# One named table set for exponential and logarithm on ScalarE, in the gates and the second layer's mixer

**Profile.** One profiled execution on the slowest core, in us unless ns is written; L12 is line 12 of the kernel. 1 busy time (PEld: TensorE's weight loads), 2 busy tenths in 40 slices (PEclk: granted clock), 3 DMA queues, 4 the chain that ended last, 5 costly groups with the idle time before them and its releaser, 6 DMA issues.

```text
span 2167.6 us, 30224 instructions
## 1 busy us (share of the span) xinstructions
PE 2091.3 (96%) x10504; PEld 1705.3 (79%) x10504; DVE 1566.6 (72%) x2095; ACT 1251.7 (58%) x1624; POOL 17.8 (1%) x31
## 2 busy tenths in 40 slices
PE   7999998899999999999898999999999999999998
PEld 6687657759997768998656888888888888888887
DVE  6256535686664765553358989899898989989897
ACT  2221226644444364443346878788787878878786
POOL 0000000000000000001000000000000000000000
PEclk9999999999999999999999999999999999999999
DMA  9667644236553316553316999999899999989995
GB/s 309 167 232 258 242 175 150 93 100 213 178 200 98 106 58 212 179 186 114 117 59 219 372 338 361 364 334 376 322 381 331 363 345 356 379 320 381 330 363 211
DMA packets 272062, 536.14 MB, mean 247 GB/s; under 512 B 29156, under 2 KB 80877, under 8 KB 271725
## 3 DMA queue, kind: packets, MB, share of 16 engines
q1 hardware_dynamic: 266061, 527.54, 68.4%
q10 hardware_dynamic: 5072, 4.36, 0.8%
q0 software_dynamic: 848, 3.15, 0.4%
HBM read 531.87 MB, written 3.14 MB: 247 GB/s over the span
## 4 chain that ended last, share of the span: by engine, by line
PE 90%; DVE 5%; ACT 2%; DMA 1%; issue 1%; ACTq 0%; DVEq 0%; SPq 0%
PE sum L1523 12%; PE bank L719 9%; PE bank L1505 9%; PE bank L1507 9%; PE bank L1506 9%; PE sum L1164 6%; PE sum L781 6%; PE bank L1181 3%; PE bank L1183 3%; PE bank L1182 3%; PE bank L1457 1%; PE bank L735 1%; PE sum L1271 1%; PE bank L1491 1%; DMA relrow<-arena 1%
## 5 line engine op out<-in xcount | busy, mean ns | idle before, releaser
L2916 DVE TENSOR_TENSOR x_lo<-ring,x_hi 128x1024 fp32r<-128x1024 f32 x672 | 784.6, 1221 | 72.1 <-ACT x_hi L2065 47.2
L2065 ACT ACTIVATE x_hi<-ring 128x1024 fp32r<-128x1024 f32 x648 | 672.7, 1060 | 150.3 <-PE bank L1507 86.1
L1505 PE MATMUL bank<-x_hi,hg_hi 128*128 128x512 f32 x896 | 354.4, 396 | 1.2 <-DVE xtr L2874 1.2
L1507 PE MATMUL bank<-x_hi,hg_lo 128*128 128x512 f32 x896 | 349.5, 390 | 0.0
L1506 PE MATMUL bank<-x_lo,hg_hi 128*128 128x512 f32 x896 | 348.9, 389 | 0.0
L2273 DVE TENSOR_TENSOR w_lo<-ring,w_hi 128x1024 fp32r<-128x1024 f32 x130 | 158.0, 1225 | 114.7 <-ACT w_hi L1875 112.9
L719 PE MATMUL bank<-hT,ring 128*128 128x256 f32 x1024 | 231.2, 387 | 2.3 <-DVE hT L2160 2.3
L719 PEld LDWEIGHTS bank<-hT,ring 128*128 128x128 f32 x1024 | 198.5, 195 | 35.1 <-issue 7.5
L1875 ACT ACTIVATE w_hi<-ring 128x1024 fp32r<-128x1024 f32 x130 | 136.9, 1060 | 147.5 <-PE bank L1183 76.3
L1507 PEld LDWEIGHTS bank<-x_hi,hg_lo 128*128 128x128 f32 x896 | 168.1, 188 | 35.8
L1505 PEld LDWEIGHTS bank<-x_hi,hg_hi 128*128 128x128 f32 x896 | 168.4, 188 | 35.0 <-DVE xtr L2874 1.4
(11 more groups left out here) (481 smaller groups left out, 2844.5 us busy)
## 6 DMA issues: line engine op xcount, KB each, us to landing
ring<-in_sw_we_gate SPq DMA_DIRECT2D x114, 1024.0 KB, 6.8
ring<-in_sw_we_up SPq DMA_DIRECT2D x112, 1024.0 KB, 6.7
ring<-in_sw_we_down SPq DMA_DIRECT2D x112, 1024.0 KB, 6.9
ring<-in_w_in SPq DMA_DIRECT2D x36, 1024.0 KB, 7.5
ring<-in_w_ff SPq DMA_DIRECT2D x32, 1024.0 KB, 5.3
ring<-in_ada_w SPq DMA_DIRECT2D x24, 1024.0 KB, 7.2
ring<-in_w_out SPq DMA_DIRECT2D x12, 1024.0 KB, 7.3
ring<-in_cv_w_gate SPq DMA_DIRECT2D x11, 1024.0 KB, 5.1
```

What stands on the lines that cost most here:

```text
L1505: mm(ps[b][:, :], hg_hi[:, k, :], hi[:, cols], start=(k == 0), stop=False)
L1507: last = mm(ps[b][:, :], hg_lo[:, k, :], hi[:, cols], start=False, stop=(k == KC - 1))
L2065: go(f(x_hi[:, hp % MSLOTS, :], ring[:, s, lo:lo + PIECE // 2], ACT.Copy), c.sig("hi_ready", hp))
L2916: v.tensor_tensor(x_lo[:, hp % MSLOTS, :], ring[:, s, lo:lo + PIECE // 2], x_hi[:, hp % MSLOTS, :].bitcast(F32), ALU.subtract).then_inc(c. ...
```

**Timings so far.**

| what | value |
|---|---|
| median of 3 runs | 2167.21 us |
| lowest and highest | 2163.68 and 2168.63 us |
| span of the profiled execution | 2167.6 us |
| TensorE matmuls busy | 2091.3 us (96%) |
| VectorE busy | 1566.6 us (72%) |
| ScalarE busy | 1251.7 us (58%) |
| chain that ended last | PE 90%, DVE 5%, ACT 2%, DMA 1%, issue 1% |

**Task.**

```python
# block 1, gates of the mLSTM
log_f = jax.nn.log_sigmoid(f_pre)              # f_pre: 4 heads x 256 tokens

# block 2, stick-breaking attention, 8 heads of 64, query blocks of 128
z = einsum("bhqd,bhkd->bhqk", qb, kb) * scale
causal = s_idx[None, :] < t_idx[:, None]
log_beta = jax.nn.log_sigmoid(z)
log_1m = jnp.where(causal, jax.nn.log_sigmoid(-z), 0.0)
suffix = lax.cumsum(log_1m, axis=3, reverse=True) - log_1m
a = jnp.where(causal, jnp.exp(log_beta + suffix), 0.0)
out = einsum("bhqk,bhkd->bhqd", a, vb)

# block 2, differential attention, 4 heads
w = p[:, :, 0] - lam * p[:, :, 1]              # p: softmax; lam from exp(lambda_q . lambda_k)
```

**Patch.** Two instructions are added, each of which loads the table set `natural_log_exp_and_others` by its name: one ahead of the gates' Abs, one ahead of the lambda exponent in the mixer. Nothing else in the source changes; other table loads are placed by the compiler.

```diff
             act.dma_start(rw[:, :, :], A["sw_router_3"][0].rearrange("(k p) n -> p k n", p=P)).then_inc(c.sem("rw_in"), 16)
 
+            act.preload_act_table_set("natural_log_exp_and_others")
             act.wait_ge(*c.at("gates_in"))
             do(f(lg[:, :, 0:4], gl[:, :, 4:8], ACT.Abs))
             do(f(lg[:, :, 4:8], lg[:, :, 0:4], ACT.Exp, scale=-1.0))
```

**Predicted.** Matrix products, not ScalarE, were taken to bound the kernel, with 90% of the chain of waits. Loads of 3.8 us plus 1.8 us of clock gave 5.6 us, so 2161.6 us, 8 times in 10 between 2157.5 and 2166.0 us.

**After the run.** About level: a run takes 0.26% less time than it did.

The changed kernel takes 2163.59 us (median of 13 runs, 2159.37 to 2166.39); the kernel before, run beside it, takes 2168.63 us (13 runs, 2163.68 to 2175.22). The ratio is 0.9974, with a 95% interval of 0.9965 to 0.9983: 0.26% faster, which is worth 5.6 us (the two medians by themselves differ by 5.04 us). The profiled execution has a span of 2159.7 us.

What follows compares the result with a forecast made beforehand.

Steps and rivals of the forecast that it cites:

- three loads of 1.28 us: Second layer's mixer: of eight loads removed, three count on the chain of waits, 3 x 1.28 = 3.8 us.
- 1.8 us of clock at the second wait: TensorE's work after 416.6 us: 5.4 us at granted clock 0.50 would take 2.7 us; two thirds counted, 1.8 us.
- The gates: One table load goes there, but 64 matmuls cover that stretch for 14.01 us, so nothing is counted.
- What goes: Mixer: four loads ahead of Ln, three of the stick's Exp, one in the softplus, 10.3 us of ScalarE; gates: one.
- The rival that automatic loads would stay beside the named ones: Strongest way to not faster: 2.6 us more on ScalarE, half showing, 2168.5 us; no chance of its own given.
- The load at 372.43 us: Mixer: lies on the chain; without it TensorE starts the first stick sums 1.28 us sooner.
- The loads near 391 and 395 us: Mixer: hold back halves of the weights and the third pair's logs; one of the two counted, 1.28 us.
- The load at 408.10 us: Mixer: lies on the chain in full, so its removal counts 1.28 us.
- A shorter wait may also keep TensorE's clock: Mixer, before 416.6 us: TensorE idles 3.5 of 6.6 us, then runs at the lower clock; 1.8 us counted.
- TensorE as full from 380 us on: Mixer: TensorE is full from 380 to 402 us and ScalarE waits on it for its next buffers.

**Why the forecast total came out, and which of its steps did not.**

**Main cause.** The kernel became 0.26% faster (ratio 0.9974, 0.9965 to 0.9983, worth 5.6 us), and what got shorter is the second layer's mixer, where eight table loads are gone: TensorE waits less there, and behind one of its waits its clock no longer falls. Two waits of TensorE matter: the first stands ahead of the first stick sums, the second ahead of the third pair's output. The stage meant here runs from ScalarE's weight copy ahead of the first softplus to the first exponential of the differential heads. In one trace of each kernel it fell from 72.63 to 67.06 us. Of these 5.57 us, 3.00 us are shorter waits (the two kernels compared with TensorE kept busy by extra matmuls in both waits: 68.57 against 65.57 us). 1.53 us are the upper clock level kept behind the first wait: up to the weight copy that begins the chain into the second wait the gain is 4.53 us (40.62 to 36.09 us), 3.00 us of it waits. The last 1.04 us are a shorter low-clock stretch behind the second wait; that the change caused these is not shown.

**Size and direction.** Forecast were 5.6 us and 2161.6 us; measured were a ratio worth 5.6 us and 2163.59 us, beside a kernel before that ran at 2168.63 rather than 2167.21 us. The total was right, but in part by luck. The forecast added three loads of 1.28 us and 1.8 us of clock at the second wait. The stage shows 1.13, 1.87 and 0.00 us for the loads, 1.53 us of clock at the first wait, which was not counted, and at most 1.04 us at the second. What was counted too high and what was left out cancelled.

**The gates, forecast at nothing because TensorE's matmuls cover that stretch: nothing was measured.** With the named load in the gates alone the ratio was 1.0001 (0.9990 to 1.0013).

**What goes: right.** Eight loads went in the mixer and one in the gates. The rival that automatic loads would stay beside the named ones did not happen; one load is left between 340 and 440 us.

**The load at 372.43 us, ahead of the first softplus's Ln, forecast to let TensorE start 1.28 us sooner: right in mechanism, 1.13 us in size.** The next weight copy now waits 0.18 us for TensorE; the chain of the kernel before had given this load 1.09 us.

**The loads near 391 and 395 us, ahead of the first stick exponential and the third softplus's Ln, forecast as one load of the two: undersized.** Waits gave 3.00 us in all; less 1.13 us for the first, 1.87 us stay. Three other loads put back into the changed kernel cost nothing (stage 67.07 against 67.06 us). So the 1.87 us belong to these two and the two of the second softplus, which no run told apart.

**The load at 408.10 us, ahead of the fourth softplus's Ln, "on the chain in full": this step failed.** It was forecast at 1.28 us and gave nothing. With it and the loads of the second and third stick exponential put back into the changed kernel, the weight copy behind it did not move (36.10 us from the stage's start, 36.09 us without them; one execution). That copy needs a buffer from TensorE as well as a free ScalarE. In the kernel before TensorE began its next half at 410.08 us and ScalarE the copy at 410.36 us; in the changed kernel, where the copy visibly waits for TensorE, the two are again 0.28 us apart (404.45 and 404.73 us). So the buffer came free just when the load and its Ln were done, and the chain named ScalarE by a hair.

**"A shorter wait may also keep TensorE's clock", placed at the second wait: the mechanism holds, but not there.** The second wait did not get shorter: 3.53 us in both traces, as TensorE's own progress releases the copy ahead of it, and from that copy to TensorE's next matmul it takes 6.29 and 6.28 us. The clock fell behind it in all six kernels that leave it empty, and from the copy before it to the copy behind it took 13.58 to 14.80 us, against 12.08 and 12.09 us where extra matmuls filled it. The first wait did get shorter, 3.81 to 2.68 us, and there the clock stayed up. The forecast did not count that: it took TensorE as full from 380 us on, while the first 4.4 us of this in the kernel before ran at a granted clock of 0.62. That the wait sets this fall is borne out: with the load ahead of the first softplus's Ln put back alone the wait was 3.81 us again, the clock fell again, and 1.28 us of load cost 2.74 us up to the next copy that TensorE released; with all loads kept and the first wait filled, the clock stayed up, and that stretch took 15.25 instead of 16.80 us.

**The two clock levels in the rows.** Behind the first wait of the kernel before the 256-column matmuls start 0.21 us apart at first, and 0.12 us from 384.5 us on. The Trainium skill (TensorE: Matmul & The Clock Gate, "Wait — 56ns, not 53.3ns?") has matmuls start N columns over 1.2 GHz apart when the array is cold, and N over 2.4 GHz plus some 2.5 ns once warm; that makes 213 and 109 ns for 256 columns, an estimate by that page. The lower level agrees, and the upper is a little slower here.

**What stays open.** The low-clock stretch behind the second wait cost 2.5 to 2.7 us over the filled one in the kernel before and in the two with one named load, and 1.5 to 1.6 us in the three others, which all hold both named loads. Whether the last 1.04 us belong to the change or to where in time that stretch happened to fall is not settled: with the named load in the mixer alone they did not appear, and the one in the gates alone brought none. The whole times do not settle it either. The named load in the mixer alone gave a ratio of 0.9988 (0.9977 to 0.9998), some 2.6 us, where its stage was 4.35 us shorter; its interval overlaps that of the whole change, so that the gates' load adds something beside the mixer's is not excluded. With both waits filled and all loads kept, the time (0.9983 to 1.0005) did not show the 4.06 us that its trace shows in the stage. The clock also falls elsewhere in some executions and not in others: in the trace with the load ahead of the first Ln put back it was 0.83 in 480 to 490 us, where the changed kernel, with the same instructions, had 1.00.

**What to carry to other kernels.**

Where exponential and logarithm alternate on ScalarE, load the set that holds both by name. Each load saved is 1.28 us of ScalarE, but only what no other engine's work hides shortens the kernel: here eight loads were 10.3 us of ScalarE and 3.00 us of waits. Before counting a load that stands on the chain, look at the second condition of the instruction behind it: here the buffer that the weight copy needs came free at practically the same moment as ScalarE, so the load ahead of the fourth softplus's Ln was worth nothing. Look at the granted clock behind each wait of TensorE: a wait that is cut and is then no longer followed by a fall pays twice, and a wait that stays can be filled with spare matmuls, worth 1.5 us more of the mixer's stage here (67.06 to 65.57 us), though the whole time does not resolve that (ratio 0.9969, 0.9958 to 0.9981, against 0.9974, 0.9965 to 0.9983).

**What was not expected of the hardware.**

One table load of 1.28 us cost 2.74 us in the mixer, since TensorE's clock fell behind the wait that it lengthened. A wait of TensorE of 3.81 us was followed by the lower level in three traces of three, one of 2.68 us in none of the three that have it. A wait of 3.53 us was followed by it in six of six, and what that cost differed by 1.2 us between two kernels with the same instructions in that stretch: from copy to copy it took 14.80 us with the named load in the mixer alone and 13.58 us with both named loads. All else in the stage repeated to some 0.02 us between like kernels.

The compiler's own placement put a load ahead of each of the mixer's eight changes between Exp and Ln, though one set holds both. The Trainium skill (ScalarE: Activation LUTs, "Table sets: the hidden batching unit") names `natural_log_exp_and_others` as that set, with one load for Ln and then Exp; the trace of the changed kernel agrees, with four Ln and 25 Exp behind one load.
